# MLP up-projection on one Trainium2 core: weight tiles stationary, the high and low parts of x side by side as moving operand, the norm scale squared and applied at the end

## The chip, the cores and the metric

One core of a Trainium2 chip runs one program. The time is the device time of one execution in microseconds (us). TensorE is PE in the profile's rows, its weight loads PEld, VectorE is DVE, ScalarE is ACT, GpSimd is POOL and SyncE is SP. A line number such as L1364 is a line of the kernel.

## What is computed

A two-layer encoder trunk: 256 tokens, 2048 channels. The first layer mixes with a Mamba-2 scan, the second with latent attention. After the mixer both layers run the same MLP, and this is where the change lies:

```
def rmsnorm(x, g):
    xf = x.astype(jnp.float32)
    y = xf * lax.rsqrt(jnp.mean(xf * xf, axis=-1, keepdims=True) + EPS)
    return (y * g.astype(jnp.float32)).astype(x.dtype)

def sq_relu_mlp(hn, w1, w2):
    return jnp.square(jax.nn.relu(hn @ w1)) @ w2

h = h + sq_relu_mlp(rmsnorm(h, ln_mlp[i]), mlp_w1[i], mlp_w2[i])
```

w1 is 2048 x 8192 and w2 is 8192 x 2048, both float32.

## The kernel before

**Precision.** Every float32 product is made of three products of a rounded format (fp32r in the rows): a value is split into a high part and the rest, and high x high, high x low and low x high are summed. `xa` and `ya` hold activations channel-major (channels on partitions, tokens along a row), each as a tile of high parts and one of low parts. `w_hi` and `w_lo` hold the weights.

**The stream of weights.** All weights pass through one pipeline in chunks of 256 rows x 512 columns (512 KB). SP's queue loads a chunk into one of 8 `raw` buffers; ACT makes `w_hi` from it (L550) into one of 4 buffers, once TensorE has used the chunk four before (semaphore `used`); DVE makes `w_lo` (L934, semaphore `lo`); TensorE multiplies (`half_chunk`, L1364 to L1366). Eight chunks are a unit (`unit`): a full sum over 2048 rows for 512 output columns.

**One chunk on TensorE.** x is the stationary operand and the weights move. For each of 2 blocks of 128 rows and 2 halves of the tokens there are three matmuls with 512 moving columns: 12 matmuls. The result is token-major: 128 tokens on partitions, 512 features along a bank. Pairs of banks "A" and "B" are used in turn.

**The MLP** (`mlp` in each engine's part) runs q = 0 to 3 over quarters of the 8192 features. Each quarter has four up units (j = 0 to 3; x from `xa`) and then four down units (x from `ya`), 32 up units in two layers. Unit j = 0 of the next quarter's up part stands behind the down units of this one. Three of the quarters are a loop (`w.rounds`, L92 to L106), the last is written out. Between an up unit and its use by the down units stand:

- ACT, `take` at slot 3 of the next unit (L569): relu of the bank times the norm scale `rstd`, twice 512 elements, into `r_sb`.
- DVE, `square` at slot 3 (L1166): `sq_sb` = `r_sb` squared.
- TensorE, `turn_middle` behind chunk 1 of the next unit (L1416): eight transposes of 128 x 128, `sq_sb` to the PSUM tile `tp`.
- ACT (L580) and DVE (L951) at slot 5: the high and low parts of `tp` into `ya`.

A "slot n" job stands behind the engine's n-th chunk of a unit in its instruction stream. `add` on DVE (L970) adds a finished down unit's two banks to the residual `h`. `turn_h` transposes blocks of `h`, `gain` on DVE (L960) multiplies them with the norm's gain into `tmp`, and the high and low parts of `tmp` go into `xa`. POOL makes `rstd` (L471). After the MLP a short product with `pt` (256 rows) and the gate follow (`gates`).

Of the kernel before, what the change touches and what calls it, by code (L numbers as in the profile page):

```python
# [108 lines left out]
MLP_ROUND = {"G": 64, "act": 4, "ahi": 4, "Tu": 4, "r": 4, "sq": 4, "hadd": 4}  # L109
# [8 lines left out]
def trunk_kernel(nc, x, p, positions, ln_mix, ln_mlp, mlp_w1, mlp_w2, ple_norm, ple_gate_w, ple_proj_w,  # L118
# [4 lines left out]
    with ctx:  # L123
# [9 lines left out]
        xa = sb("xa_hi", [P, KT, TOK], F32R), sb("xa_lo", [P, KT, TOK], F32R)  # L133
# [12 lines left out]
        power = sb("power", [P, 6, 16])  # L146
# [8 lines left out]
        def part(*shape):  # L155
# [48 lines left out]
        bank = [ctx.enter_context(nc.psum_tensor(f"acc{n}", [P, 512], F32)) for n in range(4)]  # L204
        acc = {"A": bank[0:2], "B": bank[2:4]}
        tp = ctx.enter_context(nc.psum_tensor("tp", [P, 4, TOK], F32))
        mid = [ctx.enter_context(nc.psum_tensor(f"mid{n}", [P, 512], F32)) for n in range(2)]
        tflat = tp[:, :, :].rearrange("p a b -> p (a b)")
        ttok = tflat.rearrange("p (t n) -> p t n", t=NT)
        tbank = tflat[:, 0:512]  # L210

# [21 lines left out]
            "Tu",  # L233
            "Tp",
            "r",
            "sq",
# [87 lines left out]
        def _(sp):  # L324
# [55 lines left out]
            def mlp(layer):  # L380
                up, down = mlp_w1[layer], mlp_w2[layer]
                unit(up, c512(0))
                with w.rounds(3, MLP_ROUND) as q:
                    for j in range(1, 4):
                        unit(up, bass.ds(q * D + 512 * j, 512))
                    for n in range(NB):
                        unit(down, c512(512 * n), q * KT)
                    unit(up, bass.ds(q * D + D, 512))
# [45 lines left out]
        def _(pool):  # L434
# [106 lines left out]
        def _(act):  # L541
# [188 lines left out]
            def mlp(layer, pp, first):  # L730
                n = 1 + 3 * layer
                src = tp[:, :, :]

                def middle(pair, j):
# [5 lines left out]
                act.wait_ge(S["rs"], n + 1)  # L740
                with w.rounds(3, MLP_ROUND):
                    for j in range(4):
                        unit(middle(pp[j % 2], j))
                    for j in range(4):
                        unit()
                for j in range(4):
                    unit(middle(pp[j % 2], j))
# [165 lines left out]
        def _(dve):  # L913
# [60 lines left out]

            on("Tv")
# [186 lines left out]
            def mlp(layer, pp, first):  # L1162
                def middle(pair, j):
# [6 lines left out]
                with w.rounds(3, MLP_ROUND):  # L1170
                    for j in range(4):
                        unit(middle(pp[j % 2], j))
                    for j in range(4):
                        unit({3: [add(pp[j % 2], j)]})
                for j in range(4):
                    unit(middle(pp[j % 2], j))
                for j in range(3):
                    jobs = {3: [add(pp[j % 2], j)], 5: [gain(V_PLE + 16 * layer + 4 * j)], 6: [lo(tiles(xa, j))]}
                    if j == 2:
                        jobs[0] = [lo((pt[0][:, :, :], pt[1][:, :, :]), tp[:, 0:2, :])]  # L1180
                    unit(jobs)

            def gates(layer, pp):
# [10 lines left out]
                unit({3: [add(pp[1], 3)]}, halves=4)  # L1194
# [9 lines left out]
                else:  # L1204
# [3 lines left out]
            mlp(0, "BA", {0: [lo(tiles(xa, 0))], 1: [gain(V_MLP + 4), add_out(2)], 2: [lo(tiles(xa, 1))],  # L1208
                          3: [gain(V_MLP + 8), add_out(3)], 4: [lo(tiles(xa, 2))],
# [127 lines left out]
        def _(pe):  # L1337
# [200 lines left out]
            def mlp(layer, pp, turns, posted):  # L1538
                def turn_middle():
                    on("sq")  # L1540
                    hold("T", "act")
                    flip(lambda j, t: sq_sb[:, t, P * j:P * j + P], feature, 4, NT).then_inc(S["Tu"], 1)
# [7 lines left out]
                unit(xa, pp[0], "r", turns, needs(posted))  # L1550
                with w.rounds(3, MLP_ROUND):
                    for j in range(1, 4):
                        unit(xa, pp[j % 2], "r", {1: [turn_middle]})
                    unit(ya, pp[0], "hadd", {1: [turn_middle]}, needs(3))
                    for j in range(1, 4):
                        unit(ya, pp[j % 2], "hadd")
                    unit(xa, pp[0], "r")
                for j in range(1, 4):
                    unit(xa, pp[j % 2], "r", {1: [turn_middle]})
                unit(ya, pp[0], "hadd", {1: [turn_middle]}, needs(3))  # L1560
# [167 lines left out]
```

## Time and profile before

| | before |
|---|---|
| median of 3 runs | 2691.85 us (2691.37 to 2693.55) |
| span of the profiled execution, the only time listed for it | 2692.3 us |
| PE busy | 2624.0 us (97%), 12154 matmuls |
| PEld busy | 2173.7 us (81%) |
| DVE busy | 1571.0 us (58%) |
| ACT busy | 1270.4 us (47%) |
| HBM traffic | 178 GB/s over the span, DMA engines busy 50 to 60% in most slices |
| chain that ended last | PE 88%, issue 6%, POOL 3%, DVE 2%, ACT 1% |

The "chain that ended last" follows the last instruction back to what released it. Matmuls are pipelined: the duration in a matmul's row is its way through the array, and the time that it costs is the distance from its start to the next one's start. For the same reason a busy share of 97% does not say how fast matmuls follow one another.

### The profile page before, as it was taken

The page shows a single profiled execution, that of the slowest core. Times are in us where ns is not written, and L with a number is a line of the kernel's source. Part 1 is how long each engine was busy: PE and PEld are TensorE (multiplying, and loading weights), DVE is VectorE, ACT ScalarE, POOL GpSimd, SP SyncE. Part 2 cuts the span into 40 slices and gives each one's busy share as a digit, 9 for nine tenths or more (in the row PEclk, how much of TensorE's full clock was granted, in tenths as well). Part 3 has the DMA queues.
Part 4 walks back from the last instruction along what each step waited for, and adds up shares of the span by engine and source line. Part 5 has one row for each costly group of instructions (what it writes and reads, how often), then busy time and mean ns, then how long its engine had stood idle before and what let it go on. Part 6 is the DMA issues. An engine that isn't in the chain of part 4 may idle for free.

```text
span 2692.3 us, 33510 instructions
## 1 busy us (share of the span) xinstructions
PE 2624.0 (97%) x12154; PEld 2173.7 (81%) x12154; DVE 1571.0 (58%) x1766; ACT 1270.4 (47%) x1505; POOL 121.0 (4%) x234
## 2 busy tenths in 40 slices
PE   7999999999999999999999998899999999999998
PEld 6888888888788888888888886778888888888887
DVE  5677777776755554555555665556555555555554
ACT  5654455544444443443444555644444434434453
POOL 0000000000000000000000004220000000000000
PEclk9999999999999999999999998999999999999999
DMA  6655565555565666666655543345666666665553
GB/s 209 188 183 176 189 195 187 185 187 165 158 189 190 190 187 189 188 188 195 187 185 186 183 138 95 100 133 182 187 193 189 186 193 187 188 193 185 189 180 125
DMA packets 251163, 479.56 MB, mean 178 GB/s; under 512 B 19882, under 2 KB 22964, under 8 KB 250804
## 3 DMA queue, kind: packets, MB, share of 16 engines
q1 hardware_dynamic: 246196, 464.78, 55.3%
q0 software_dynamic: 2880, 10.49, 1.3%
q10 hardware_dynamic: 1984, 2.85, 0.3%
q8 instruction: 73, 1.20, 0.2%
q14 instruction: 30, 0.25, 0.0%
HBM read 475.90 MB, written 2.16 MB: 178 GB/s over the span
## 4 chain that ended last, share of the span: by engine, by line
PE 88%; issue 6%; POOL 3%; DVE 2%; ACT 1%; DMA 0%; SPq 0%; POOLq 0%; ACTq 0%; DVEq 0%
PE acc L1364 28%; PE acc L1366 28%; PE acc L1365 28%; PE tp L1416 3%; PE mid L1494 1%; POOL small L471 1%; DVE w_lo L934 1%; ACT w_hi L550 0%; DVE xa_lo L951 0%; DVE tmp L960 0%; DMA scratch<-in_ssm_norm 0%; POOL scratch L520 0%; POOL scratch L524 0%; PE tp L1496 0%; POOL scratch L523 0%
## 5 line engine op out<-in xcount | busy, mean ns | idle before, releaser
L934 DVE TENSOR_TENSOR w_lo<-raw,w_hi 128x1024 fp32r<-128x1024 f32 (+1 forms) x890 | 1085.3, 1225 | 1032.7 <-ACT w_hi L550 1032.5
L550 ACT ACTIVATE w_hi<-raw 128x1024 fp32r<-128x1024 f32 (+1 forms) x890 | 933.3, 1054 | 1150.8 <-PE acc L1366 1150.8
L1364 PE MATMUL acc<-w_hi,xa_hi 128*128 128x512 f32 x2016 | 796.9, 395 | 2.8 <-ACT scratch L569 2.0
L1366 PE MATMUL acc<-w_hi,xa_lo 128*128 128x512 f32 x2016 | 787.2, 390 | 0.0
L1365 PE MATMUL acc<-w_lo,xa_hi 128*128 128x512 f32 x2016 | 786.8, 390 | 0.0
L1364 PE MATMUL acc<-w_hi,ya_hi 128*128 128x512 f32 (+1 forms) x1504 | 591.3, 393 | 10.4 <-DVE w_lo L934 7.2
L1366 PE MATMUL acc<-w_hi,ya_lo 128*128 128x512 f32 (+1 forms) x1504 | 584.5, 389 | 0.0
L1365 PE MATMUL acc<-w_lo,ya_hi 128*128 128x512 f32 (+1 forms) x1504 | 584.1, 388 | 0.0
L1364 PEld LDWEIGHTS acc<-w_hi,xa_hi 128*128 128x128 f32 x2016 | 379.4, 188 | 82.0 <-issue 3.9
L1366 PEld LDWEIGHTS acc<-w_hi,xa_lo 128*128 128x128 f32 x2016 | 379.7, 188 | 79.9
L1365 PEld LDWEIGHTS acc<-w_lo,xa_hi 128*128 128x128 f32 x2016 | 379.9, 188 | 78.0 <-issue 1.7
L1364 PEld LDWEIGHTS acc<-w_hi,ya_hi 128*128 128x128 f32 x1504 | 284.0, 189 | 69.6 <-DVE w_lo L934 8.4
L1366 PEld LDWEIGHTS acc<-w_hi,ya_lo 128*128 128x128 f32 x1504 | 283.6, 189 | 58.7
L1365 PEld LDWEIGHTS acc<-w_lo,ya_hi 128*128 128x128 f32 x1504 | 284.0, 189 | 56.4 <-issue 0.2
L970 DVE TENSOR_TENSOR h<-acc,h 128x512 f32<-128x512 f32 x136 | 87.1, 682 | 4.9 <-PE acc L1366 4.9
L477 POOL TENSOR_TENSOR ssq<-ssq 128x4 f32<-128x4 f32 x6 | 1.2, 203 | 1716.9 <-ACT junk L591 1716.9
L569 ACT ACTIVATE r_sb<-acc,rstd 128x512 f32<-128x512 f32 x106 | 66.3, 675 | 9.8 <-PE acc L1366 9.8
L951 DVE TENSOR_TENSOR ya_lo<-tp,ya_hi 128x1024 fp32r<-128x1024 f32 (+2 forms) x48 | 45.7, 952 | 5.9 <-ACT ya_hi L580 5.9
L580 ACT ACTIVATE xa_hi<-tmp 128x1024 fp32r<-128x1024 f32 x23 | 24.4, 1060 | 44.1 <-DVE tmp L960 43.0
L580 ACT ACTIVATE ya_hi<-tp 128x1024 fp32r<-128x1024 f32 (+2 forms) x48 | 38.4, 801 | 10.8 <-PE tp L1670 10.8
L1416 PEld LDWEIGHTS tp<-ident,sq_sb 128*128 128x128 f32 x328 | 38.1, 140 | 5.9 <-DVE sq_sb L1128 0.7
L1416 PE MATMUL tp<-ident,sq_sb 128*128 128x128 f32 x328 | 42.5, 272 | 0.3 <-DVE sq_sb L1128 0.3
(215 smaller groups left out, 1186.3 us busy)
## 6 DMA issues: line engine op xcount, KB each, us to landing
raw<-in_mlp_w SPq DMA_DIRECT2D x512, 512.0 KB, 3.7
raw<-in_ssm_in_w SPq DMA_DIRECT2D x161, 512.0 KB, 4.3
raw<-in_ssm_out_w SPq DMA_DIRECT2D x64, 512.0 KB, 4.0
raw<-in_ple_gate_w SPq DMA_DIRECT2D x64, 512.0 KB, 4.7
raw<-in_mla_out_w SPq DMA_DIRECT2D x32, 512.0 KB, 3.7
scratch<-cumulative POOLq DMA_DIRECT2D x16, 512.0 KB, 6.3
raw<-in_ple_proj_w SPq DMA_DIRECT2D x8, 512.0 KB, 4.7
raw<-in_w_dq SPq DMA_DIRECT2D x8, 512.0 KB, 4.3
```

Source lines behind the costliest of these rows:

```text
L471: return pool.tensor_tensor(dst, dst, power[:, 0, 0:m], ALU.pow)
L550: act.activation(w_hi[:, g % SPL, :, 0:cols], raw[:, g % RAW, :, 0:cols], ACT.Copy)\
L569: last = act.activation(dst(t), acc[pair][t][:, 0:dst(t).free_size()], func, scale=scale)
L580: act.activation(dst, tmp[:, :, :] if src is None else src, ACT.Copy)\
L934: dve.tensor_tensor(w_lo[:, g % SPL, :, 0:cols], raw[:, g % RAW, :, 0:cols], w_hi[:, g % SPL, :, 0:cols].bitcast(F32), ALU.subtract).then_ ...
L951: signal(dve.tensor_tensor(dst[1], tmp[:, :, :] if src is None else src, dst[0].bitcast(F32), ALU.subtract), "act")
L970: last = dve.tensor_tensor(v, acc[pair][t][:, :], v, ALU.add)
L1364: pe.matmul(dst, xh, wh, start=first and k == 0, stop=False)
L1365: pe.matmul(dst, xh, wl, start=False, stop=False)
L1366: mm = pe.matmul(dst, xl, wh, start=False, stop=last and k == 1)
L1416: last = pe.transpose(per(j, t), src(j, t), ident[:, :])
L1494: pe.matmul(mid[b][:, HDIM * n:HDIM * n + HDIM], dec[b][:, n], xdt[:, b, n], start=True, stop=True)
```

## The change

The up units are computed the other way round. The weight tile (128 x 128) is stationary, and `xa` moves. The high and low parts of `xa` now lie in one tile `xa_both`, so that one matmul with `w_hi` takes both as its 512 moving columns (two pieces of 256), and a second one with `w_lo` takes the high part alone (256 columns). A chunk is then 4 blocks of features x 2 blocks of rows x 2 matmuls. The result is channel-major: one bank of 512 for each 128 features, holding high + low-weight products for the tokens in its first 256 columns and the x-low product in the other 256. A unit takes four banks: a pair of "A"/"B" with "M" (the former `mid`) or "T" (the former `tp`).

ACT copies the second halves of the four banks to `r_sb` (`k_t`), DVE adds the first halves and then forms max(u, 0) * u in one instruction into `sq_sb` (`q_t`), and ACT and DVE split that into `ya`. There is no transpose, and the semaphore `Tu` is gone. The scale `rstd` is not applied before the relu. It is positive, and relu(s u)^2 = s^2 relu(u)^2, so that `add_scaled` on DVE multiplies the down unit's result by `rstd_sq`, which POOL forms. The loop over three quarters is written out on every engine. At the start of layer 0's MLP, DVE's list of jobs is in another order.

```diff
-        xa = sb("xa_hi", [P, KT, TOK], F32R), sb("xa_lo", [P, KT, TOK], F32R)
+        xa_both = sb("xa", [P, 2, KT, TOK], F32R)
+        xa = xa_both[:, 0], xa_both[:, 1]
...
+        halves = {"A": acc_a[:, :, :], "B": acc_b[:, :, :], "M": mid_both[:, :, :],
+                  "T": tflat.rearrange("p (b n) -> p b n", b=2)}
```

POOL, in `stream_root`:

```diff
-                root(rstd[:, n], D, rstd[:, n]).then_inc(S["rs"], 1)
+                last = root(rstd[:, n], D, rstd[:, n])
+                if n in (1, 4):
+                    own(last)
+                    last = pool.tensor_tensor(rstd_sq[:, n // 3], rstd[:, n], rstd[:, n], ALU.mult)
+                last.then_inc(S["rs"], 1)
```

ACT, in `mlp`:

```diff
-                    return {3: [take(lambda t: r_sb[:, t], pair, "r", ACT.Relu, n)],
-                            5: [act_hi(tiles(ya, j), src, "Tu")]}
+                    def second_term(before):
+                        act.wait_ge(S["used"], before)
+                        for m, half in enumerate((pp[0] + "M", "T" + pp[1])[j % 2]):
+                            w.tick("r")
+                            act.activation(k_t[:, 2 * m:2 * m + 2], halves[half][:, :, TOK:2 * TOK], ACT.Copy)                                .then_inc(S["r"], 1)
+                    return {3: [second_term], 5: [act_hi(tiles(ya, j), q_t, "sq")]}
...
-                with w.rounds(3, MLP_ROUND):
+                for q in range(3):
```

DVE, the new `add_scaled`, then `square` and the order of jobs in layer 0:

```diff
+            def add_scaled(pair, blk, layer):
+
+                def job(before):
+                    dve.wait_ge(S["used"], w.at("G", before))
+                    for t in range(NT):
+                        v = h[:, t, c512(512 * blk)]
+                        last = dve.scalar_tensor_tensor(v, acc[pair][t][:, :], rstd_sq[:, layer, t:t + 1], v,
+                                                        ALU.mult, ALU.add)
                     signal(last, "hadd")
                 return job
...
-                        on("r")
-                        signal(dve.tensor_tensor(sq_sb[:, :, :], r_sb[:, :, :], r_sb[:, :, :], ALU.mult), "sq")
-                    return {3: [square], 5: [lo(tiles(ya, j), tp[:, :, :])]}
+                        for m, half in enumerate((pp[0] + "M", "T" + pp[1])[j % 2]):
+                            on("r")
+                            v = k_t[:, 2 * m:2 * m + 2]
+                            signal(dve.tensor_tensor(v, halves[half][:, :, 0:TOK], v, ALU.add), "u")
+                        dve.wait_ge(S["u"], w.now("u"))
+                        signal(dve.scalar_tensor_tensor(q_t, k_t, 0.0, k_t, ALU.max, ALU.mult), "sq")
+                    return {3: [square], 5: [lo(tiles(ya, j), q_t)]}
...
-            mlp(0, "BA", {0: [lo(tiles(xa, 0))], 1: [gain(V_MLP + 4), add_out(2)], 2: [lo(tiles(xa, 1))],
-                          3: [gain(V_MLP + 8), add_out(3)], 4: [lo(tiles(xa, 2))],
+            mlp(0, "BA", {0: [lo(tiles(xa, 0))], 1: [add_out(2), gain(V_MLP + 4), add_out(3)], 2: [lo(tiles(xa, 1))],
+                          3: [gain(V_MLP + 8)], 4: [lo(tiles(xa, 2))],
                           5: [gain(V_MLP + 12)], 6: [lo(tiles(xa, 3))]})
```

TensorE, in `mlp`:

```diff
-                def turn_middle():
-                    on("sq")
-                    hold("T", "act")
-                    flip(lambda j, t: sq_sb[:, t, P * j:P * j + P], feature, 4, NT).then_inc(S["Tu"], 1)
+                def up(j, jobs=None, need=None):
+                    for n in range(8):
...
+                        for f in range(4):
+                            half = (pp[0] + "M", "T" + pp[1])[j % 2][f // 2]
+                            if n == 0 and f % 2 == 0:
+                                hold(half, "u")
+                            dst = halves[half][:, f % 2]
+                            for k in range(2):
+                                wh, wl = (v[:, g % SPL, k, P * f:P * f + P] for v in (w_hi, w_lo))
+                                pe.matmul(dst.rearrange("p (a t) -> p a t", a=2), wh, xa_both[:, :, 2 * n + k],
+                                          start=n == 0 and k == 0, stop=False)
+                                mm = pe.matmul(dst[:, 0:TOK], wl, xa_both[:, 0, 2 * n + k],
+                                               start=False, stop=n == 7 and k == 1)
+                        mm.then_inc(S["used"], 1)
```

**TensorE, inside an up unit.** In the kernel before, the end of chunk 1 of a unit, the transposes and the start of chunk 2 (the unit is one of the MLP; `tp` is the PSUM tile, `ident` the identity):

```order
L1364 MATMUL acc<-w_hi,xa_hi 128x512
L1365 MATMUL acc<-w_lo,xa_hi 128x512
L1366 MATMUL acc<-w_hi,xa_lo 128x512
L1352 REGISTER_ALU
L1345 REGISTER_ALU [waits sq]
L1416 MATMUL tp<-ident,sq_sb 128x128 [waits act]
L1416 MATMUL tp<-ident,sq_sb 128x128 x7
L1357 REGISTER_ALU
L1364 MATMUL acc<-w_hi,xa_hi 128x512 [waits lo]
```

In the changed kernel, the start of an up unit with j = 1; the rows with `mid` end the unit before it, and `tp` and `acc_a` own its banks:

```order
L1581 MATMUL mid<-xa,w_hi 128x512
L1583 MATMUL mid<-xa,w_lo 128x256
L1581 MATMUL tp<-xa,w_hi 128x512 [waits act,lo]
L1583 MATMUL tp<-xa,w_lo 128x256
L1581 MATMUL tp<-xa,w_hi 128x512
L1583 MATMUL tp<-xa,w_lo 128x256
L1581 MATMUL tp<-xa,w_hi 128x512
L1583 MATMUL tp<-xa,w_lo 128x256
L1581 MATMUL acc_a<-xa,w_hi 128x512 [waits hadd]
```

A chunk has 16 matmuls in pairs of 512 and 256 columns where it had 12 of 512, and no transposes stand between chunks.

**DVE, start of layer 0's MLP.** Before (`lo(tiles(xa, 1))` is the row with xa_lo; L970 is `add`):

```order
L934 TENSOR_TENSOR w_lo<-raw,w_hi 128x1024 [waits hi]
L960 TENSOR_TENSOR tmp<-tp,vt 128x1024 [waits Th]
L970 TENSOR_TENSOR h<-acc,h 128x512 [waits used]
L970 TENSOR_TENSOR h<-acc,h 128x512
L934 TENSOR_TENSOR w_lo<-raw,w_hi 128x1024 [waits hi]
L951 TENSOR_TENSOR xa_lo<-tmp,xa_hi 128x1024 [waits ahi]
```

Now (L981 is `add`, L971 `gain`, L945 the weights' low part):

```order
L945 TENSOR_TENSOR w_lo<-raw,w_hi 128x1024 [waits hi]
L981 TENSOR_TENSOR h<-acc_b,h 128x512 [waits used]
L981 TENSOR_TENSOR h<-acc_b,h 128x512
L971 TENSOR_TENSOR tmp<-tp,vt 128x1024 [waits Th]
L981 TENSOR_TENSOR h<-acc_a,h 128x512 [waits used]
L981 TENSOR_TENSOR h<-acc_a,h 128x512
L945 TENSOR_TENSOR w_lo<-raw,w_hi 128x1024 [waits hi]
L962 TENSOR_TENSOR xa<-tmp,xa 128x1024 [waits ahi]
```

Both additions of the last projection now stand ahead of the low part of x's second block; the second one stood two chunks later.

## Rows read from the trace of the kernel before

**Rows 1.** The page: span, and busy time with instruction counts of each engine
```profile
span 2692.3 us, 33510 instructions
PE 2624.0 (97%) x12154; PEld 2173.7 (81%) x12154; DVE 1571.0 (58%) x1766; ACT 1270.4 (47%) x1505; POOL 121.0 (4%) x234
```

**Rows 2.** Busy time by stretch: stretch, us, PE, PEld, DVE, ACT, POOL, clock, DMA, GB/s
```profile
1314.03:1336.69 22.66, 22.66 (x105) 18.84 (x104) 12.10 (x10) 10.55 (x11) 0.00 (x0) 1.00 0.60 184
1204.21:1225.97 21.76, 21.76 (x98) 18.02 (x97) 11.01 (x10) 8.49 (x8) 0.00 (x0) 1.00 0.62 192
1354.00:1600.00 246.00, 242.60 (x1123) 200.27 (x1122) 147.26 (x130) 122.81 (x154) 4.05 (x13) 1.00 0.56 176
```

**Rows 3.** Timeline of PE around two groups of transposes: start us, duration us
```profile
1314.03 1.03 PE L1416 MATMUL tp<-ident,sq_sb 128*128 128x128 f32 x8
1314.82 0.48 PE L1364 MATMUL acc<-w_hi,xa_hi 128*128 128x512 f32 x1
...
1336.69 1.04 PE L1416 MATMUL tp<-ident,sq_sb 128*128 128x128 f32 x8
```

**Rows 4.** Timeline of PE, first and last of 37 matmuls of an up unit
```profile
1299.74 0.39 PE L1364 MATMUL acc<-w_hi,xa_hi 128*128 128x512 f32 x1
...
1307.90 0.39 PE L1364 MATMUL acc<-w_hi,xa_hi 128*128 128x512 f32 x1
```

**Rows 5.** Timeline of PE, first and last of 21 matmuls with 256 columns
```profile
1613.11 0.28 PE L1364 MATMUL acc<-w_hi,ya_hi 128*128 128x256 f32 x1
...
1615.50 0.28 PE L1366 MATMUL acc<-w_hi,ya_lo 128*128 128x256 f32 x1
```

**Rows 6.** Timeline of PEld in the same stretch, two neighbours
```profile
1615.26 0.19 PEld L1365 LDWEIGHTS acc<-w_lo,ya_hi 128*128 128x128 f32 x1
1615.38 0.19 PEld L1366 LDWEIGHTS acc<-w_hi,ya_lo 128*128 128x128 f32 x1
```

**Rows 7.** Groups of DVE and ACT by form: count, busy us, mean ns, idle before
```profile
L934 DVE TENSOR_TENSOR w_lo<-raw,w_hi 128x1024 fp32r<-128x1024 f32 x882 | 1079.9, 1230 | 1002.7 <-ACT w_hi L550 1002.5
L970 DVE TENSOR_TENSOR h<-acc,h 128x512 f32<-128x512 f32 x136 | 87.1, 682 | 4.9 <-PE acc L1366 4.9
L569 ACT ACTIVATE r_sb<-acc,rstd 128x512 f32<-128x512 f32 x106 | 66.3, 675 | 9.8 <-PE acc L1366 9.8
L1166 DVE TENSOR_TENSOR sq_sb<-r_sb 128x1024 f32<-128x1024 f32 x32 | 39.2, 1226 | 0.0
L1066 DVE SCALAR_TENSOR_TENSOR tmp<-tp,scratch,tmp 128x254 f32<-128x254 f32 x32 | 13.2, 476 | 0.3
```

**Rows 8.** Who waited for whom: total us, times, longest us
```profile
ACT w_hi L550 <- PE acc L1366: 1150.8, 734, 6.4
```

**Rows 9.** Timeline at the start of layer 0's MLP, DVE and then PE
```profile
724.58 1.23 DVE L960 TENSOR_TENSOR tmp<-tp,vt 128x1024 f32<-128x1024 f32 x1 [0.85 <-PE tp L1416]
725.72 1.28 DVE L970 TENSOR_TENSOR h<-acc,h 128x512 f32<-128x512 f32 x2
...
729.02 1.22 DVE L951 TENSOR_TENSOR xa_lo<-tmp,xa_hi 128x1024 fp32r<-128x1024 f32 x1
...
730.38 1.06 PE L1416 MATMUL tp<-ident,h 128*128 128x128 f32 x8 [0.33 <-DVE xa_lo L951]
...
737.29 1.06 PE L1416 MATMUL tp<-ident,h 128*128 128x128 f32 x8 [0.38 <-DVE xa_lo L951]
```

**Rows 10.** Timeline of PE, two early chunks behind a loop edge in layer 0
```profile
929.27 0.39 PE L1366 MATMUL acc<-w_hi,xa_lo 128*128 128x512 f32 x1
930.17 0.49 PE L1364 MATMUL acc<-w_hi,xa_hi 128*128 128x512 f32 x1 [0.50 <-issue]
...
1107.75 0.39 PE L1366 MATMUL acc<-w_hi,xa_lo 128*128 128x512 f32 x1
1108.10 0.49 PE L1364 MATMUL acc<-w_hi,xa_hi 128*128 128x512 f32 x1
```

**Rows 11.** Timeline of PE, the first wait behind layer 0's MLP
```profile
1448.88 0.50 PE L1364 MATMUL acc<-w_hi,pt_hi 128*128 128x512 f32 x1 [0.95 <-DVE h L970]
```

More of the change, by code:

```diff
@@ L382, in mlp @@
                 unit(up, c512(0))
-                with w.rounds(3, MLP_ROUND) as q:
+                for q in range(3):
                     for j in range(1, 4):
-                        unit(up, bass.ds(q * D + 512 * j, 512))
+                        unit(up, c512(q * D + 512 * j))
                     for n in range(NB):
                         unit(down, c512(512 * n), q * KT)
-                    unit(up, bass.ds(q * D + D, 512))
+                    unit(up, c512(q * D + D))
                 for j in range(1, 4):
@@ L1162, in mlp, with middle @@
             def mlp(layer, pp, first):
-                def middle(pair, j):
+                def middle(j):
                     def square(before):
-                        on("r")
-                        signal(dve.tensor_tensor(sq_sb[:, :, :], r_sb[:, :, :], r_sb[:, :, :], ALU.mult), "sq")
-                    return {3: [square], 5: [lo(tiles(ya, j), tp[:, :, :])]}
+                        for m, half in enumerate((pp[0] + "M", "T" + pp[1])[j % 2]):
[5 more added lines that the diff above has]
+                    return {3: [square], 5: [lo(tiles(ya, j), q_t)]}
                 unit(first)
-                with w.rounds(3, MLP_ROUND):
+                for q in range(3):
                     for j in range(4):
-                        unit(middle(pp[j % 2], j))
+                        unit(middle(j))
+                    if q == 0:
+                        dve.wait_ge(S["rs"], 3 * layer + 2)
                     for j in range(4):
-                        unit({3: [add(pp[j % 2], j)]})
+                        unit({3: [add_scaled(pp[j % 2], j, layer)]})
                 for j in range(4):
-                    unit(middle(pp[j % 2], j))
+                    unit(middle(j))
                 for j in range(3):
-                    jobs = {3: [add(pp[j % 2], j)], 5: [gain(V_PLE + 16 * layer + 4 * j)], 6: [lo(tiles(xa, j))]}
+                    jobs = {3: [add_scaled(pp[j % 2], j, layer)], 5: [gain(V_PLE + 16 * layer + 4 * j)], 6: [lo(tiles(xa, j))]}
                     if j == 2:
@@ L1192, in gated @@
                     return job
-                unit({3: [add(pp[1], 3)]}, halves=4)
+                unit({3: [add_scaled(pp[1], 3, layer)]}, halves=4)
                 unit({1: [gain(V_PLE + 16 * layer + 12)], 4: [lo(tiles(xa, 3))]})
@@ L1538, in mlp @@
             def mlp(layer, pp, turns, posted):
-                def turn_middle():
-                    on("sq")
-                    hold("T", "act")
-                    flip(lambda j, t: sq_sb[:, t, P * j:P * j + P], feature, 4, NT).then_inc(S["Tu"], 1)
+                def up(j, jobs=None, need=None):
+                    for n in range(8):
+                        if need and n % 2 == 0:
+                            pe.wait_ge(S["act"], need[n // 2])
+                        g = w.tick("G")
+                        pe.wait_ge(S["lo"], g + 1)
+                        for f in range(4):
[10 more added lines that the diff above has]
+                        mm.then_inc(S["used"], 1)
+                        for job in (jobs or {}).get(n, ()):
+                            job()
                 def turn_p():
@@ L1549, in mlp @@
                 base = 32 + 24 * layer + 12
-                unit(xa, pp[0], "r", turns, needs(posted))
-                with w.rounds(3, MLP_ROUND):
+                up(0, turns, needs(posted))
+                for q in range(4):
                     for j in range(1, 4):
[L1553 to L1560, printed above, removed]
+                        up(j)
+                    done = w.k["act"]
+                    w.skip("act", 4)
+                    unit(ya, pp[0], "hadd", None, range(done + 1, done + 5))
+                    if q < 3:
+                        for j in range(1, 4):
+                            unit(ya, pp[j % 2], "hadd")
+                        up(0)
                 unit(ya, pp[1], "hadd", {1: [turn_h(0, base + 1)]})
```

23 lines of the change are left out of this document (13 added, 10 removed).

## The prediction

> **What bounds the kernel now.** The page comes first: TensorE is busy 97% of the span, and none of the other engines passes 58% [rows 1]. A busy share says little about the distance between matmuls, so the stretches come next: over one up unit of the MLP (from one group of transposes to the next) PE has no idle time, DVE is busy 12.10 of 22.66 us and ACT 10.55, at full clock (1.00, that is 2.4 GHz) [rows 2]. Last the waits: ACT's largest, 1150.8 us in 734 times, is for TensorE to give back a weight buffer [rows 8]. The other engines run ahead and wait for TensorE. So in the MLP the time is the sum of the starts of TensorE's instructions, and the change is to be costed there.
>
> An up unit is 96 matmuls and eight transposes. From one group of transposes to the next it takes 1336.69 - 1314.03 = 22.66 us [rows 3]; a unit without them takes 21.76 [rows 2], which is 96 x 0.2267: 36 steps in 1307.90 - 1299.74 = 8.16 us [rows 4]. 512 columns at 2.4 GHz are 0.2133 us, so that each start of a matmul costs 0.0134 beyond its columns.
>
> **What is removed.** The group of transposes costs 22.66 - 21.76 = 0.90 us of TensorE's time. (The page counts 328 transposes from `sq_sb` with the scan's; in the MLP there are 32 groups.) Sum: **-32 x 0.90 = -28.8 us**. The relu with scale on ACT, 2 x 0.675 [rows 7], turns into two copies of the same size, at no cost: ACT has over half its time free.
>
> **What is added on TensorE.** The columns of a chunk are the same, 12 x 512 = 8 x 512 + 8 x 256, but there are 16 matmuls. The 512-column matmul costs 0.2267 [rows 4]. A 256-column one between full weight loads stands in the attention: 20 steps in 1615.50 - 1613.11 = 2.39 us, 0.1195 each [rows 5], 0.0128 beyond its columns. A chunk takes 8 x (0.2267 + 0.1195) = 2.770 us where it took 2.720. Over 32 units x 8 chunks that is **256 x 0.050 = +12.7 us**. The alternation of the two sizes, and a moving operand in two pieces, no row shows. Bounds: if the short one took half of the long one's time (0.1134), the addition would be 0; if every second piece cost what a start costs, 0.0134 x 2048 = 27.4 us would be added to it. I take 0.1195, from the only row with this size and weights, and no price for the second piece, because the pieces are read one after the other and no weight is exchanged between them; both ends are rivals below.
>
> Here the Trainium skill counts differently. "TensorE: Matmul & The Clock Gate", section "Back-to-back issue gap", gives N / 2.4 + 2.5 ns between warm matmuls. The row disagrees: 226.7 ns, not 215.8. By the page the four extra starts of a chunk would cost 10 ns, 2.6 us in all, and the sum would be 10 us lower.
>
> **What is added elsewhere, and its cover.** On DVE a unit had eight low parts, the square and one more low part. It gets 2 x 0.68 for the additions (as L970), about 1.23 to 1.3 for the max-multiply on 1024 elements (L1166 takes 1.226) and 1.22 for the low part: 8 x 1.23 + 1.36 + 1.3 + 1.22 = 13.7 us [rows 7] of a unit of 8 x 2.770 = 22.16. The chunk order gives the slack: a buffer given back is full again after 1.06 (ACT) + 1.23 us, while TensorE has three chunks, 8.3 us, in hand; the burst at a unit's start, 0.6 for ACT's first copy and 2.6 on DVE, fits into the 6 us left. `ya`'s last block is asked for at chunk 6 of the first down unit, 16 us in, and stands there after slot 5 in both kernels. The banks: a unit takes back four banks that the unit two before filled, 20 us after DVE's additions. If that cover were gone, the burst would stand on TensorE's path at 2 to 3 us a unit. `rstd_sq` is one more small POOL operation, and is asked for four units later: 0.
>
> `add_scaled` is a scalar-tensor-tensor. L1066 takes 476 ns for 254 columns; by the slope of L970 and L1166 ((1226 - 682) / 512 = 1.06 ns a column) that is 750 ns for 512, against 682 [rows 7]. It matters only where TensorE waits for it: behind each layer's last down unit there are 0.95 us of wait for `h` [rows 11], two additions long. **+0.3 us** for both layers.
>
> **The moved jobs** in layer 0's start. TensorE waits 0.33 us there at `turn_h` of block 2 for x's low part of block 1, and 0.38 two chunks later for that of block 2 [rows 9]. DVE now has the addition of output block 3 in front of that low part, and that one can't begin before TensorE's last chunk of the projection ends, about 727.2. So: 727.3 + 1.28 (two additions) + 1.14 (weights' low part, as the starts of neighbours lie apart) + 1.22 = 730.9 to 731.0, against 730.2 (729.02 + 1.22) [rows 9]. The transposes start 0.7 later; the second wait stays near its size, since the addition has left the path two chunks on. **+0.7 us**; ends 0 and +1.5. DVE is the queue that the wait holds up; behind it stand two weight chunks, which are due later.
>
> **The loop** is written out. Behind its first loop edge TensorE shows a step of 0.90 us in place of 0.23, charged to "issue", and behind the second one of 0.35 [rows 10]; layer 1's edges show none. Straight code runs without: from 1354 to 1600 us PE is busy 242.6 of 246 us [rows 2]. **-0.8 us**, ends -1.1 and 0. SP's loads come from the same queue in the same order: 0.
>
> Sum: -28.8 + 12.7 + 0.3 + 0.7 - 0.8 = -15.9. The profiled execution has 2692.3 us, so 2676.4. The runs' median lies 0.4 below it, which gives **2676.0 us**, 0.6% faster. A measurement of this kernel tells some 0.2% (5.4 us) from no change.
>
> **Rivals.**
>
> 1. *Starts hide under the long matmul.* A short matmul then costs half a long one, the chunk stays at 2.720, and only the gain is left: 2676.0 - 12.7 = 2663.3. For it: nothing in the rows. Against it: 0.1195 [rows 5]. The page's 2.5 ns would give 2666. 7%.
> 2. *The second piece of the moving operand costs a start* (slower). Place: each 512-column matmul of an up unit, 2048 of them, whose two pieces lie 16 KB apart in a partition. Price 0.0134: 2676.0 + 27.4 = 2703.4. It decides from 15.9 / 2048 = 0.0078 us a piece upward. For it: all moving operands of the rows that I read are one piece. Against it: the array needs no new weights there. 8%.
> 3. *Weight loads bound the unit* (slower). A load's row lasts 0.19 us [rows 6]. If loads could not overlap, 16 would take 3.04 us of a chunk, 0.27 over 2.770, and 256 chunks 69 us: 2745. Against it: loads of 0.19 start 0.12 apart [rows 6]. The Trainium skill, "Perfetto Trace Analysis", section "Identifying the Most-Contended Engine", judges TensorE by the busy share of LDWEIGHTS, and by that measure the change looks bad: it adds 1024 loads, takes 256 away, and the share goes from 81% toward 87%. The rows show that share can pass 100% here, so it isn't a bound. 3%.
> 4. *The written-out code is late in coming.* PE's program grows from 6425 to 10346 rows. Price 0.67 us a stall (0.90 - 0.23 [rows 10]); a dozen are +8, 2684; 24 would eat the gain. Against it: the straight stretch above. 6%.
> 5. *The transposes' time isn't won* because TensorE then waits for DVE's additions: 2676.0 + 28.8 = 2704.8. Against it: the cover above. 2%.
>
> **Numbers.** The forecast has 74%, and lies by its own terms between 2673 and 2680. Range 2663 to 2690: it takes in rivals 1 and 4, and leaves out 13%. Faster by over 0.2% (under 2686.5) are the forecast, rival 1 and half of rival 4: 0.84. Within 0.2%: 0.04. Slower: 0.12.
>
> **What would show it.** In the changed profile starts in an up unit alternate between 0.227 and 0.120 us and a chunk takes 2.77; up units are 22.16 us apart, with nothing of L1416 between; DVE is busy 13 to 14 us of them and PE shows no wait for `u` or `w_lo`; the first wait at layer 0's start grows by some 0.7 us; the steps of rows 10 are gone. A pair of 0.347 + 0.013 or more speaks for rival 2, a pair of 0.38 for rival 3, waits for "issue" for rival 4. The forecast is wrong if the pair costs over 0.354 us.

## The result and the profile after

The changed kernel takes 2688.85 us (median of 19 runs, 2685.69 to 2691.76), the kernel before 2691.94 us (19 runs, 2688.88 to 2696.12). The ratio is 0.9984, 95% interval [0.9978, 0.9991]: faster by 0.16%, 3.1 us, where the forecast was 15.9 us. It lies inside the 0.2% that I had set as "no change", and near the upper end of the range (2690.0).

The page of the changed kernel, the lines that answer to [rows 1]:

```profile
span 2684.6 us, 32986 instructions
PE 2616.1 (97%) x12922; PEld 2195.2 (82%) x12922; DVE 1610.9 (60%) x1830; ACT 1265.3 (47%) x1505; POOL 121.1 (5%) x236
```

Nothing stands out here. DVE has 40 us more to do, TensorE is still busy 97%. The profiled execution took 2686.24 us in all, 1.6 us more than its span. So [rows 1]'s span of 2692.3 belongs to an execution of some 2693.9 us, 2 us above the median, and the median doesn't lie "0.4 below it". The forecast of 2676.0 isn't touched by that: it is also the median of 2691.9 less 15.9.

Next, the stretches from the first up unit to the end of the last down unit, changed kernel, layer 0 and layer 1, and two up units of layer 0, one in quarter 0 and one in quarter 1 (columns as in [rows 2]):

```profile
751.81:773.99 22.18, 22.18 (x130) 19.40 (x129) 13.27 (x12) 10.41 (x11) 0.00 (x0) 1.00 0.65 189
928.03:950.64 22.61, 22.61 (x130) 19.60 (x129) 13.27 (x12) 10.40 (x11) 0.00 (x0) 1.00 0.65 186
726.23:1441.13 714.90, 713.78 (x3629) 605.82 (x3628) 404.04 (x365) 314.19 (x332) 2.53 (x6) 1.00 0.65 189
1862.30:2574.80 712.50, 712.50 (x3621) 605.70 (x3620) 399.51 (x361) 311.40 (x325) 1.69 (x6) 1.00 0.65 190
```

And the same two MLPs in the kernel before:

```profile
727.14:1445.05 717.91, 716.70 (x3246) 594.20 (x3245) 383.49 (x333) 316.41 (x331) 2.34 (x5) 1.00 0.61 188
1867.73:2582.57 714.84, 714.84 (x3237) 593.54 (x3236) 378.95 (x329) 313.89 (x325) 1.50 (x5) 1.00 0.61 188
```

The MLPs lost 3.01 and 2.34 us, 5.35 together. The other 2.3 us between the two spans lie where the code is the same, in the scan and the attention, and differ from run to run. The two up units have the same matmuls, no idle time on TensorE, the same work on DVE and ACT and the same clock, and yet one takes 22.18 us and the other 22.61. The first is the forecast (22.16). The second is nearly as long as an up unit with its transposes was before (22.66).

The timeline of TensorE in a unit of each kind shows where it goes. Quarter 0:

```profile
761.51 0.39 PE L1581 MATMUL acc_a<-xa,w_hi 128*128 128x512 f32 x1
761.75 0.27 PE L1583 MATMUL acc_a<-xa,w_lo 128*128 128x256 f32 x1
...
764.29 0.39 PE L1581 MATMUL acc_a<-xa,w_hi 128*128 128x512 f32 x1
```

Quarter 1, also eight pairs apart:

```profile
941.46 0.40 PE L1581 MATMUL acc_a<-xa,w_hi 128*128 128x512 f32 x1
941.70 0.28 PE L1583 MATMUL acc_a<-xa,w_lo 128*128 128x256 f32 x1
...
944.28 0.40 PE L1581 MATMUL acc_a<-xa,w_hi 128*128 128x512 f32 x1
```

764.29 - 761.51 = 2.78 us, and 944.28 - 941.46 = 2.82. Averaged over 225 and 249 pairs by their starts in the trace, a pair takes 346.7 ns in the fast stretch and 353.3 ns in the slow one: 6.7 ns more, each time. By chunks it is 2.773 and 2.8265 us. The eight stretches of up units (four quarters in two layers, 32 chunks each) divide cleanly. Quarter 0 of either layer is fast from the first unit's last transposes on; all six others are slow from their first chunks to their last. 6 x 32 x 0.053 = 10.2 us.

The rest of what was forecast can be read too. The timeline of the first unit answers to [rows 9]:

```profile
730.13 1.06 PE L1445 MATMUL tp<-ident,h 128*128 128x128 f32 x8 [0.93 <-DVE xa L962]
737.04 1.07 PE L1445 MATMUL tp<-ident,h 128*128 128x128 f32 x8 [0.19 <-DVE xa L962]
```

The first wait grew from 0.33 to 0.93 us, the second fell from 0.38 to 0.19. Behind the MLP, for [rows 11]:

```profile
1445.09 0.50 PE L1393 MATMUL acc_a<-w_hi,pt_hi 128*128 128x512 f32 x1 [1.07 <-DVE h L992]
```

1.07 in place of 0.95. The long steps behind loop edges [rows 10] are gone: from 738.2 to 1378.9 us, over the written-out quarters of layer 0, no start of a matmul lies more than 0.245 us behind the one before. The 384 matmuls of a down part in quarters 0 to 2 take 87.07 to 87.08 us, 0.2267 each.

### The profile page after: what moved, and what is told of

Same layout as the page of the kernel before. It is cut to its first block, busy times and chain, and to the rows that moved or that the text cites. A ratio compares the mean times of both kernels' runs of the same rounds, so it can differ in the third digit from the quotient of the medians.

```text
span 2684.6 us, 32986 instructions
## 1 busy us (share of the span) xinstructions
PE 2616.1 (97%) x12922; PEld 2195.2 (82%) x12922; DVE 1610.9 (60%) x1830; ACT 1265.3 (47%) x1505; POOL 121.1 (5%) x236
## 4 chain that ended last, share of the span: by engine, by line
PE 88%; issue 5%; POOL 3%; DVE 2%; ACT 1%; DMA 0%; SPq 0%; POOLq 0%; ACTq 0%; DVEq 0%
PE acc_b L1393 10%; PE acc_b L1395 10%; PE acc_b L1394 10%; PE acc_a L1393 9%; PE acc_a L1394 9%; PE acc_a L1395 9%; PE acc_a L1581 4%; PE tp L1581 4%; PE mid L1581 4%; PE acc_b L1581 4%; PE acc_a L1583 2%; PE tp L1583 2%; PE acc_b L1583 2%; PE mid L1583 2%; PE tp L1445 2%
## 5 line engine op out<-in xcount | busy, mean ns | idle before, releaser
L945 DVE TENSOR_TENSOR w_lo<-raw,w_hi 128x1024 fp32r<-128x1024 f32 (+1 forms) x890 | 1083.4, 1223 | 984.8 <-ACT w_hi L558 984.6
L1393 PE MATMUL acc_b<-w_hi,ya_hi 128*128 128x512 f32 (+1 forms) x768 | 299.2, 390 | 6.3 <-DVE w_lo L945 3.2
L1395 PE MATMUL acc_b<-w_hi,ya_lo 128*128 128x512 f32 (+1 forms) x768 | 295.7, 385 | 0.0
L1394 PE MATMUL acc_b<-w_lo,ya_hi 128*128 128x512 f32 (+1 forms) x768 | 295.5, 385 | 0.0
L1393 PE MATMUL acc_a<-w_hi,ya_hi 128*128 128x512 f32 x736 | 291.0, 395 | 2.9 <-DVE w_lo L945 2.9
L1394 PE MATMUL acc_a<-w_lo,ya_hi 128*128 128x512 f32 x736 | 288.0, 391 | 0.0
L1395 PE MATMUL acc_a<-w_hi,ya_lo 128*128 128x512 f32 x736 | 287.9, 391 | 0.0
L1393 PE MATMUL acc_a<-w_hi,xa 128*128 128x512 f32 x512 | 201.9, 394 | 2.3 <-ACT scratch L577 2.0
L1395 PE MATMUL acc_a<-w_hi,xa 128*128 128x512 f32 x512 | 199.5, 390 | 0.0
L1394 PE MATMUL acc_a<-w_lo,xa 128*128 128x512 f32 x512 | 199.4, 389 | 0.0
L1393 PE MATMUL acc_b<-w_hi,xa 128*128 128x512 f32 x480 | 193.3, 403 | 0.8 <-DVE w_lo L945 0.8
L1395 PE MATMUL acc_b<-w_hi,xa 128*128 128x512 f32 x480 | 188.6, 393 | 0.0
L1394 PE MATMUL acc_b<-w_lo,xa 128*128 128x512 f32 x480 | 188.4, 392 | 0.0
```

Of the source, the lines that this page charges most:

```text
L945: dve.tensor_tensor(w_lo[:, g % SPL, :, 0:cols], raw[:, g % RAW, :, 0:cols], w_hi[:, g % SPL, :, 0:cols].bitcast(F32), ALU.subtract).then_ ...
L1393: pe.matmul(dst, xh, wh, start=first and k == 0, stop=False)
L1394: pe.matmul(dst, xh, wl, start=False, stop=False)
L1395: mm = pe.matmul(dst, xl, wh, start=False, stop=last and k == 1)
```

## The experiments

Each kernel was compared with the kernel before on the same chip. Its own stretches were read from its trace; "slow" and "fast" mean 2.8265 and 2.773 us a chunk.

Two theories stood at the start. **A**: the step of a stream of long-short pairs is fixed by how the stream starts. In each layer's first unit the pairs come straight from the 512-column stream of the projection ahead of the MLP, run slow for two or three chunks, meet the transposes of `turn_h`, and can be fast behind them; in the later quarters nothing breaks the stream. **B**: something of the later quarters themselves slows them.

**turn8_in**: eight transposes of the identity behind chunk 1 of the first up unit of quarters 1 to 3.

```diff
+                def brk(n):
+                    def job():
+                        for b in "T":
+                            name, k = w.busy[b]
+                            pe.wait_ge(S[name], k)
+                        flip(lambda j, t: ident[:, :], feature, n // 2 if n > 1 else 1, 2 if n > 1 else 1)
+                    return job
...
-                        up(0)
+                        up(0, {1: [brk(8)]})
```

> The changed kernel with eight transposes of the identity (into tp, read by nobody) put back behind chunk 1 of unit j = 0 in quarters 1 to 3 of both layers: 6 groups of 0.90 us, 5.4 us. In the changed kernel a pair (512 and 256 columns) takes 353.3 ns in the first chunks of each layer and from quarter 1 to the end of each MLP, and 346.7 ns from the transposes in each layer's first unit to quarter 1. Theory A (how the stream of pairs starts fixes its step, and a break in it can change the step): some or all of the six stretches behind the breaks run at 346.7 ns, each worth 30 chunks x 0.053 = 1.6 us: between +5.4 us (none) and -4.2 us (all six) against the changed kernel. Theory B (something of the later quarters themselves, such as the code's place or what the other engines do, slows the pairs): all stretches stay at 353.3, +5.4 us.

Measured: 2682.70 us, ratio to the kernel before 0.9966 [0.9952, 0.9980]. All six stretches behind the breaks are fast. The first stretch of layer 0, untouched, was slow in this execution, while it had been fast in the changed kernel's profile. B falls: in the same quarters, beside the same work of the other engines, the pairs can run at the fast step, and layer 0's first stretch ran at either.

**turn8_ahead**: the same eight transposes ahead of the unit's first pair.

```diff
+                        brk(8)()
                         up(0)
```

> As turn8_in, but the eight transposes stand ahead of the unit's first pair, so that no pair follows directly on a down unit's matmuls. Theory A in its narrow form (it is the passage from the down unit's 226.7 ns stream that makes pairs slow): all six stretches run at 346.7 ns, -4.8 us against the changed kernel. In its wide form (any start can give either step): a mixture. Theory B: all at 353.3 ns, +5.4 us.

Measured: 2684.41 us, 0.9966 [0.9952, 0.9980]. Five of the six are fast, and quarter 1 of layer 0 is slow from its first pair, although no pair follows on a down unit's matmul there. The wide form of A holds, the narrow one doesn't.

**changed_again**: the changed kernel, a second profile.

> The changed kernel once more, for a second profile of it. The stretches that start directly behind a down unit should again take 353.3 ns a pair, all six; the two stretches that start behind transposes (in each layer's first unit) may take either 346.7 or 353.3. A stretch of 30 chunks at the slow step is 1.6 us; the changed kernel's runs spread over 6 us, of which that explains at most 3.3.

Measured: 2689.23 us, 0.9984 [0.9974, 0.9994]. The six stretches that start directly are slow again. Layer 0's first is slow this time, layer 1's first is fast. Timeline of TensorE, one unit of layer 0 and one of layer 1:

```profile
753.40 0.40 PE L1581 MATMUL tp<-xa,w_hi 128*128 128x512 f32 x1
...
776.01 0.40 PE L1581 MATMUL acc_b<-xa,w_hi 128*128 128x512 f32 x1
...
1888.37 0.39 PE L1581 MATMUL tp<-xa,w_hi 128*128 128x512 f32 x1
...
1910.56 0.39 PE L1581 MATMUL acc_a<-xa,w_hi 128*128 128x512 f32 x1
```

22.61 against 22.19 us. So a stretch can differ between executions of one program; that explains up to 1.6 us of the runs' spread of 6, not the rest.

**turn1_in**: one transpose in place of eight (`brk(1)`).

> turn8_in with one transpose in place of eight in each of the six groups. If a break in the stream is all it takes, the stretches behind them are free to take 346.7 ns, and the breaks cost some 0.2 us each: 6 x (1.6 - 0.2) = 8 us less than the changed kernel if all six do. If eight transposes are needed, or the step stays slow, it is 0 to 1 us more than the changed kernel.

Measured: 2678.81 us, 0.9947 [0.9931, 0.9964], 10 us below the changed kernel's median. All six stretches are fast. The timeline of TensorE at the first break:

```profile
912.32 0.28 PE L1591 MATMUL mid<-xa,w_lo 128*128 128x256 f32 x1
912.44 0.27 PE L1445 MATMUL tp<-ident 128*128 128x128 f32 x1
912.46 0.47 PE L1589 MATMUL acc_b<-xa,w_hi 128*128 128x512 f32 x1
912.78 0.28 PE L1591 MATMUL acc_b<-xa,w_lo 128*128 128x256 f32 x1
```

The two chunks around it take 2.86 us each; then each takes 2.77. A slow and a fast chunk would be 2.8265 + 2.773 = 5.60 us, so the transpose costs 0.12 us.

**by_size**: a bank's four matmuls in the order long, long, short, short. The next kernel has the order of a whole chunk changed.

```diff
                             for k in range(2):
-                                wh, wl = (v[:, g % SPL, k, P * f:P * f + P] for v in (w_hi, w_lo))
+                                wh = w_hi[:, g % SPL, k, P * f:P * f + P]
                                 pe.matmul(dst.rearrange("p (a t) -> p a t", a=2), wh, xa_both[:, :, 2 * n + k],
                                           start=n == 0 and k == 0, stop=False)
+                            for k in range(2):
+                                wl = w_lo[:, g % SPL, k, P * f:P * f + P]
                                 mm = pe.matmul(dst[:, 0:TOK], wl, xa_both[:, 0, 2 * n + k],
```

> The changed kernel with each bank's four matmuls in another order: both 512-column ones, then both 256-column ones. Theory C (each change of size costs the extra 6.6 ns in the slow stretches): the four take 700 ns in place of 706.7 there, half of the loss, and the MLPs lose 5 us less. Theory A: the step of four is fixed by its start, 693.3 or 706.7 ns by stretch, as now. If the long matmul's 226.7 and the short one's 119.5 to 120 add up undisturbed everywhere, 693.3: 10.2 us less than the changed kernel.

Measured: 2678.81 us, 0.9951 [0.9934, 0.9968], 10 us below the changed kernel. 2.7867 us a chunk in all eight stretches, also directly behind down units. Four matmuls take 696.7 ns: 3.4 above two pairs of 346.7, 10 below two of 353.3. Neither C (700) nor A (693.3 or 706.7) gives that number. What holds is that with two of a kind in a row no choice between steps was seen. The stretches account for 7.1 us of the 10 (against the first profile of the changed kernel; 8.6 against the second). That the medians show the 10.2 us of the expectation's last case is luck.

**long_then_short**: eight long ones, then eight short ones in each chunk.

> The changed kernel with a chunk's sixteen matmuls in the order: the eight with 512 columns, then the eight with 256. If a change of size costs something (between the fast stretches' 693.3 ns for four matmuls and the 695.4 of the order in twos), one change a chunk leaves 8 x 0.2267 + 8 x 0.1200 = 2.773 us a chunk everywhere, whatever the stream started with: 256 x 0.009 = 2 us less than by_size and 10 to 12 us less than the changed kernel. If the slow step is a matter of how a stream starts and not of the changes of size, some stretches would still take 2.8 us a chunk.

Measured: 2682.50 us, 0.9964 [0.9950, 0.9978]; 2.7933 us a chunk in all stretches. The first half of the expectation fails: with one change of size a chunk the chunk is longer than with four (by_size) by 6.7 ns, and not shorter. The cost isn't one per change of size. Timeline of TensorE, a unit of by_size:

```profile
1105.47 0.40 PE L1581 MATMUL tp<-xa,w_hi 128*128 128x512 f32 x1
...
1127.76 0.40 PE L1581 MATMUL acc_b<-xa,w_hi 128*128 128x512 f32 x1
```

and of long_then_short:

```profile
1106.33 0.40 PE L1581 MATMUL tp<-xa,w_hi 128*128 128x512 f32 x1
...
1128.68 0.40 PE L1581 MATMUL acc_b<-xa,w_hi 128*128 128x512 f32 x1
```

22.29 and 22.35 us.

One chunk of long_then_short shows where the cost lies (x4 stands for four matmuls, with the start of the first):

```profile
1106.33 1.09 PE L1581 MATMUL tp<-xa,w_hi 128*128 128x512 f32 x4
1107.26 1.07 PE L1581 MATMUL acc_a<-xa,w_hi 128*128 128x512 f32 x4
1108.17 0.64 PE L1587 MATMUL tp<-xa,w_lo 128*128 128x256 f32 x4
1108.64 0.64 PE L1587 MATMUL acc_a<-xa,w_lo 128*128 128x256 f32 x4
1109.12 1.09 PE L1581 MATMUL tp<-xa,w_hi 128*128 128x512 f32 x4
```

The first four long ones take 0.93 us, the next four 0.91. By their single starts in the trace the first five take 233, 236, 228, 233 and 231 ns and the last three 226.7 each; the short ones take 113, 119 and then 120. The long ones are 27.6 ns above eight times 226.7, the short ones 7.6 below eight times 120, together the 20 ns over 2.773 us. The kernel before has the same thing in the attention, where 512-column matmuls whose operand is one piece follow on 256-column ones:

```profile
1605.80 0.28 PE L1389 MATMUL acc<-xa_lo,w_hi 128*64 128x256 f32 x1
1605.91 0.40 PE L1364 MATMUL acc<-w_hi,ya_hi 128*128 128x512 f32 x1
...
1607.07 0.39 PE L1366 MATMUL acc<-w_hi,ya_lo 128*128 128x512 f32 x1
...
1608.21 0.39 PE L1365 MATMUL acc<-w_lo,ya_hi 128*128 128x512 f32 x1
```

Five starts in 1.16 us (232, 236, 228, 233 and 231 ns), the next five in 1.14. So a change from short to long matmuls costs time in the five that follow, and the trace of the kernel before could have told it.

**before_turn1**: the kernel before with one transpose of each MLP group left; seven eighths of the transposed activations are left out.

```diff
-                    flip(lambda j, t: sq_sb[:, t, P * j:P * j + P], feature, 4, NT).then_inc(S["Tu"], 1)
+                    flip(lambda j, t: sq_sb[:, t, P * j:P * j + P], feature, 1, 1).then_inc(S["Tu"], 1)
```

> The kernel before with one transpose in place of eight between the MLP's up units and ya (seven eighths of the transposed values are left out, with all waits kept). It measures the term that I took for the transposes, 0.90 us a group. Seven of eight gone, at about 0.1 us each by their starts: the distance of up units falls from 22.66 to 21.9 to 22.0 us, 32 x 0.69 = 22 us less than before. If the transposes were hidden or a wait took their place, the distance would stay near 22.66.

Measured: 2670.92 us, 0.9918 [0.9901, 0.9935]. From one unit's transpose to the next:

```profile
1302.82 0.27 PE L1416 MATMUL tp<-ident,sq_sb 128*128 128x128 f32 x1
...
1324.72 0.27 PE L1416 MATMUL tp<-ident,sq_sb 128*128 128x128 f32 x1
```

21.90 us, 0.76 below the 22.66 of [rows 3] and 0.14 above a unit without any [rows 2]. 32 x 0.76 = 24 us; the medians say 22. The gain from the transposes was real, and as large as I took it.

**old_jobs**: long_then_short with DVE's jobs in layer 0's first unit in the former order.

```diff
-            mlp(0, "BA", {0: [lo(tiles(xa, 0))], 1: [add_out(2), gain(V_MLP + 4), add_out(3)], 2: [lo(tiles(xa, 1))],
-                          3: [gain(V_MLP + 8)], 4: [lo(tiles(xa, 2))],
+            mlp(0, "BA", {0: [lo(tiles(xa, 0))], 1: [gain(V_MLP + 4), add_out(2)], 2: [lo(tiles(xa, 1))],
+                          3: [gain(V_MLP + 8), add_out(3)], 4: [lo(tiles(xa, 2))],
```

> long_then_short with the former order of DVE's jobs in layer 0's first unit. My term for the new order was +0.7 us: TensorE's first wait in that unit shrinks by 0.5 to 0.7 us and the time from the unit's start to the next unit's start falls by as much. Rival: the order is without effect (0).

Measured: 2680.86 us, 0.9956 [0.9939, 0.9973]. The first chunk with its wait takes 4.06 us in place of 4.72, 0.66 less:

```profile
730.44 1.06 PE L1445 MATMUL tp<-ident,h 128*128 128x128 f32 x8 [0.23 <-DVE xa L962]
```

The forecast of the whole time's change can't be told from the runs' spread; the stretch itself can.

**one_break**: turn1_in with the former order of jobs.

> turn1_in together with the former order of DVE's jobs in layer 0's first unit: the version that the experiments point to. Six stretches at 346.7 ns a pair (10.2 - 0.6 us less than the changed kernel), the first wait 0.66 us shorter: about 2678 us, 0.5 to 0.6% below the kernel before and 0.4% below the changed one. If a break only gives the stream a new chance, now and then a stretch stays at 353.3, +1.6 us each.

Measured: 2683.86 us, 0.9962 [0.9949, 0.9974], 6 us above the expectation, with runs from 2677.57 to 2686.68. In the profiled one, two of the six stretches behind breaks are slow, quarters 2 and 3 of layer 0, though the breaks are those of turn1_in. Timeline of TensorE, a unit of quarter 1 and the same unit of quarter 2:

```profile
932.16 0.39 PE L1589 MATMUL tp<-xa,w_hi 128*128 128x512 f32 x1
...
954.35 0.39 PE L1589 MATMUL acc_b<-xa,w_hi 128*128 128x512 f32 x1
...
1108.50 0.40 PE L1589 MATMUL tp<-xa,w_hi 128*128 128x512 f32 x1
...
1131.11 0.40 PE L1589 MATMUL acc_b<-xa,w_hi 128*128 128x512 f32 x1
```

22.19 and 22.61 us. A break gives a new chance, no certainty. The profiled execution took 2686.42 us. Against turn1_in's profiled one its MLPs are 2.5 us longer (3.2 for the two slow stretches, less 0.7 for the jobs), and what lies outside them, where the code is the same, 5.2 us. Inside the MLPs the granted clock is 1.00 in both; over the whole span it is 0.991 against 0.995.

**one_break_q0**: one more break, behind chunk 2 of unit j = 2 in quarter 0 of layer 0.

```diff
                     for j in range(1, 4):
-                        up(j)
+                        up(j, {2: [brk(1)]} if layer == 0 and q == 0 and j == 2 else None)
```

> one_break with one more transpose of the identity, behind chunk 2 of unit j = 2 in quarter 0 of layer 0, where the stream ran at 353.3 ns in three of five profiles. If a break moves a slow stream to the fast step wherever it stands, the rest of that stretch (13 chunks) takes 346.7 ns, up to 0.7 us less; if the stream was fast already, it costs 0.1 us, or makes it slow (+0.7) should the step behind a break be a matter of chance. If it is chance, six more breaks here should give at least one slow stretch; 17 of 18 breaks without a wait ahead of them have been fast so far.

Measured: 2678.96 us, 0.9949 [0.9937, 0.9962]. The stretch started slow, 2.8265 us a chunk, and behind the break takes 2.773: a break in the middle of a slow stream moves it too. All seven were fast here. Over five kernels 28 of 31 inserted breaks ended in the fast step. Of starts directly behind a down unit in quarters 1 to 3, none of 12 did.

The transposes of `turn_h` in the first units belong to this count, and they say that it isn't an even chance. In the seven profiles with long-short pairs TensorE waited 0.17 to 0.93 us ahead of two such groups in layer 0, and behind them 2 of 14 starts were fast. Layer 1's group stands in the stream without a wait: 7 of 7. With the inserted ones, 35 of 38 starts behind transposes without a wait were fast. The three misses, too, lie in layer 0. Whether it is the wait or the layer that matters, no run separates.

**by_size_old_jobs**: by_size and the former order of jobs, the version that leaves nothing to chance.

> by_size with the former order of DVE's jobs in layer 0's first unit. by_size had 2.787 us a chunk in all eight stretches, also in those directly behind a down unit, so nothing is left to chance there: 256 x 2.787. Against the changed kernel (two stretches at 2.773, six at 2.8265, or one and seven): 6 x 32 x 0.040 - 2 x 32 x 0.013 = 6.8 us less, and 0.66 us for the jobs, so 7.5 us less, 2681 us by medians (2678 to 2682 by the runs so far). If long-short pairs and the chance in them were not the cause, its stretches would spread between runs as the changed kernel's did.

Measured: 2679.33 us (2676.61 to 2680.81), 0.9946 [0.9932, 0.9960]; 2.7867 us a chunk in all eight stretches, the first chunk 4.06 us. It is 0.5% below the kernel before and 0.4% below the changed one by their medians.

The medians rest on four to six runs for most kernels. The MLPs alone tell the kernels apart more sharply. The time runs from the first up matmul to the first one behind the wait of [rows 11], both layers added, in the profiled execution:

| kernel | MLPs, us | rest of the span, us |
|---|---|---|
| before | 1440.4 | 1251.9 |
| changed | 1435.3 | 1249.3 |
| changed_again | 1436.9 | 1250.7 |
| turn8_in | 1432.6 | 1247.8 |
| turn8_ahead | 1432.2 | 1250.6 |
| turn1_in | 1428.0 | 1249.1 |
| by_size | 1428.2 | 1248.9 |
| long_then_short | 1429.9 | 1251.0 |
| old_jobs | 1429.3 | 1248.7 |
| one_break | 1430.5 | 1254.3 |
| one_break_q0 | 1426.7 | 1252.2 |
| by_size_old_jobs | 1427.6 | 1249.1 |

The rest is the same work in all twelve, and it varies by 6.5 us.

## Why the prediction was wrong

**The step that failed is the price of a long-short pair.** I added the long matmul's 0.2267 us from a stream of long ones and the short one's 0.1195 from a stream of short ones. I called the alternation of the sizes unshown and then gave it a price of nothing without a reason; only the operand's second piece got a bound (0.0134 us). The pair can run at that sum: 346.7 ns, in quarter 0. But in six or seven of eight stretches it took 353.3. The term of +12.7 us became 256 x 0.0533 = 13.6, and 10.2 more for six slow stretches (11.8 for seven). Of the 28.8 us for the transposes, which before_turn1 confirms, that leaves 3 to 5. That each change from short to long slows the matmuls behind it is shown by long_then_short and by the kernel before's attention; why a stream of pairs has two steps is open.

Point by point, with the profile of the changed kernel:

- Transposes: -28.8 forecast; 0.76 for seven and 0.14 for the eighth, 0.90 a group.
- Matmuls: +12.7 forecast, +24.2 measured (13.6, 10.2, and 0.3 for five slow chunks ahead of the transposes in the first units).
- DVE's jobs at layer 0's start: +0.7 forecast, 0.66 by old_jobs; the first wait grew by 0.60. The second wait should have stayed near its size and fell by 0.19, as the two chunks ahead of it take 0.2 us longer than before.
- Loop edges: -0.8 forecast; the steps are gone, some -1.1 [rows 10]. The Trainium skill, "Runtime: NRT & Kernel Launch", section "Instruction fetch mechanics", has it that a taken branch to code outside the two pages of program at hand must wait for a fetch, and that kernels prefer unrolling for that. The traces fit it in layer 0, where steps of 0.90 and 0.35 us [rows 10] are gone from the written-out code; layer 1's loop edges showed none before.
- `add_scaled`: +0.3 forecast; L992 takes 743 ns (750 forecast), the wait 0.12 more in each layer.
- DVE's cover: 13.7 us a unit forecast, 13.27 measured, no wait of TensorE for it.
- Load share: from 81% toward 87% forecast, 82% measured. The page counts loads that overlap once: 12922 rows of 0.188 us would be 2429 us, and it has 2195.2. So its share can't pass 100%, as rival 3 had it; only the sum of the rows can.
- The formula N / 2.4 + 2.5 ns, which the prediction took from the Trainium skill, "TensorE: Matmul & The Clock Gate", section "Back-to-back issue gap", for a stream, is given there for a matmul by itself. No row here bears it out: 226.7 ns [rows 4].

-28.8 + 24.2 + 0.6 - 0.2 - 1.1 = -5.3 for the MLPs up to their last down unit; 5.35 is what the stretches lost. The medians differ by 3.1. The second profile has 3.8 us for the MLPs (716.45 in place of 714.90 in layer 0), since layer 0's first stretch is slow there, as in five of the seven profiles with pairs. With 0.25 us for the waits behind the last down units 3.5 remain, and the rest of the program varies by more than the difference.

Of the rivals, 2 had the right place and half the size: 6.7 ns a pair, just under the 7.8 from which it would have eaten the gain. Its mechanism fails: the same two-piece operand runs at 346.7 in other stretches and at 226.7 ns a matmul in long_then_short's last three of eight, and the one-piece operand shows the same slow steps behind a change of size. Rival 1 fails by 0.0533 us a chunk. Rival 3 fails: loads of 0.188 us start 0.115 us apart, which they couldn't if they stood in line. Rival 4 fails: no step for "issue" in the written-out MLPs. Rival 5 fails as the transposes' time was won.

What stays open: what in TensorE holds the extra 6.7 ns, and what decides at a start. That the loads of weights and the matmuls settle into a fixed offset to each other is a guess from the pattern, nothing that a row shows; in both kinds of stretch a load's row starts 2 to 5 ns after a matmul's. Nor is it explained why the five long matmuls behind a change are slower, only that they are.

## What to carry to other kernels

Prices read from uniform streams of long and of short matmuls don't have to add up in a mixed one: look for a row of the mixture, and if there is none, put the range around a few nanoseconds times the number of pairs: 2048 x 6.7 ns is 13.7 us, most of the 15.9 that were forecast. A place where one size follows on the other is such a row too, if its single starts are read. When a stream of the same instructions has two speeds in one trace, compare how each stretch starts before looking for a cause in what it does. A fixed order that keeps like with like (here long, long, short, short) gives up a little against the best step, and in 16 stretches of two kernels it never took the worst.

## What the runs showed of the hardware

- A stream of alternating matmuls of 512 and 256 columns ran at 346.7 or 353.3 ns a pair, at a granted clock of 1.00, and kept its step over up to 32 chunks (256 pairs). Behind a single transpose of 128 x 128 put into it, at a cost of 0.12 us, 17 of 19 went on at the fast step; behind eight, 11 of 12.
- Behind a change from 256 to 512 columns the first five long matmuls started 233, 236, 228, 233 and 231 ns apart in place of 226.7, with the moving operand in one piece or in two.
- The mean steps of uniform streams (226.7 and 120.0 ns), of pairs (346.7 and 353.3 ns) and of chunks (2.7733, 2.7867, 2.7933 and 2.8267 us) are near multiples of 6.67 ns, 16 periods of 2.4 GHz. Single steps in a mixed stream aren't (231, 236, 112, 117 ns), nor are by_size's four matmuls (696.7).
- Inside a stream of 512-column matmuls eight transposes cost 0.90 us and one costs 0.14.
